# Weight places in the merge, step orders in the feed-forward part, and queues of the last stores in a hybrid DeltaNet and neighbourhood-attention layer

### What is the reference?

```python
def merge(o_dn, o_na, gt, w_pa, w_pb, w_out):
    g_a, g_b = jnp.split(jax.nn.sigmoid(gt), 2, axis=-1)
    return (g_a * (o_dn @ w_pa) + g_b * (o_na @ w_pb)) @ w_out

def swiglu(h, w1, w3, w2):                 # 1024 -> 2816 (twice) -> 1024
    return (jax.nn.silu(h @ w1) * (h @ w3)) @ w2

x = x + g1 * merge(o_dn, o_na, gt, w_pa, w_pb, w_out)
x = x + g2 * swiglu(modulate(x, norm2_g, sh2, sc2), w1, w3, w2)   # y_sample, y_prompt
```

### Which lines change?

Three things. (1) Merge: `pb_big` gets four places instead of two; three blocks are rounded during the attention's last pairs of heads and the fourth right behind it, block n + 4 after block n is finished, and the splits of `w_out` move to later steps. (2) FFN: in an up turn that follows an odd up turn ScalarE takes snap1 ahead of the B22 split of the tile before and the S4 and A22 splits of its own weights; around the joints between up and down turns VectorE and ScalarE do the same work in another order, and in the last round the transposes of a finished output tile come after three products of the next turn instead of one. (3) The last tile's latents are stored as soon as they are copied, and the last two context tiles are stored by ScalarE's queue.

```diff
-PB_HI = {PAIRS_OF_HEADS - 3: 0, PAIRS_OF_HEADS - 2: 1}
+PB_HI = {PAIRS_OF_HEADS - 3: 0, PAIRS_OF_HEADS - 2: 1, PAIRS_OF_HEADS - 1: 2}
+def early_snap(n):
+    return n > FIRST and TURNS[n - 1][0] == "up" and not even(n - 1)
...
-        pb_big = sb("pb_big", [P, 2, KP, P], merging, F32R)
+        pb_first = sb("pb_first", [P, 2, KP, P], merging, F32R)
...
+        pb_more = sb("pb_more", [P, 2, KP, P], merging, F32R)
+        pb_big = [t[:, i, :, :] for t in (pb_first, pb_more) for i in range(2)]
...
             def pb_hi_of(n):
-                if n >= 2:
-                    e.wait_ge(pb_mm, n - 1)
-                e.activation(pb_big[:, n % 2, :, :], pb_slot[n % 4], ACT.Copy).then_inc(pb_hi, 1)
+                if n >= 4:
+                    e.wait_ge(pb_mm, n - 3)
+                e.activation(pb_big[n % 4], pb_slot[n % 4], ACT.Copy).then_inc(pb_hi, 1)
...
+            pb_hi_of(3)
             for n in range(KD):                      # ScalarE, merge
-                if n + 2 < KD:
-                    pb_hi_of(n + 2)
-                if n in (1, 3):
-                    wo_hi_of(n // 2)
+                if n in (3, 4):
+                    wo_hi_of(n - 3)
                 e.wait_ge(y_sum, 2 * n + 2)
                 e.activation(y_big[:, n, :], ysum[:, n % 2, :], ACT.Copy).then_inc(y_hi, 1)
+                if n + 4 < KD:
+                    pb_hi_of(n + 4)
...
+            pb_lo_of(2)                              # VectorE, before the merge's loop
             na_lo_of(KP - 1)
+            pb_lo_of(3)
...
-                if n == 0:                           # VectorE, in the merge's loop
-                    pb_lo_of(2)
-                if 0 < n < KD - 2:
-                    pb_lo_of(n + 2)
-                if n in (2, 4):
-                    wo_lo_of(n // 2 - 1)
+                if 0 < n < KD - 3:
+                    pb_lo_of(n + 3)
+                if n in (5, 6):
+                    wo_lo_of(n - 5)
...
                 if kind == "up":                     # ScalarE, FFN
-                    keep("snap1", n)
+                    if not early_snap(n):
+                        keep("snap1", n)
...
                         hid_big(n, "D3")
+                        if not joint:
+                            keep("snap1", n + 1)
                         hid_big(n, "B22")
                         sum_big(n + 1, "S4")
                         plain_big(n + 1, "A22")
...
                     plain_big(n + 1, "A11")          # ScalarE, down turns
+                    sums_big(n + 1, "S1")
                 if q == len(ROUNDS) - 1 and g:
                     for s in range(2):
                         y_out(g - 1, s)
                 if n < LAST:
-                    sums_big(n + 1, "S1", "S2")
+                    sums_big(n + 1, "S2")
...
                             sum_small(n + 1, "S2")   # VectorE, an odd up turn before an up turn
+                            hidden(0, n)
                             hid_small(n, "D2")
-                        hidden(0, n)
-                        sum_down(n, "D4")
+                            sum_down(n, "D4")
+                        else:                        # before a down turn
+                            hidden(0, n)
...
                 if TURNS[n][1][1] == 0:              # VectorE, first down turn of a round
+                    sum_small(n, "S2")
                     result(n, "y11a")
-                    sum_small(n, "S2")
                     hid_small(n - 1, "D2")
+                    sum_down(n - 1, "D4")
                     hid_small(n - 1, "B21")
                     sum_small(n, "S3")
                     hid_small(n - 1, "D3")
+                    result(n, "y12a")
                     result(n, "y22b")
-                    result(n, "y12a")
                     sum_small(n, "S4")
                     hid_small(n - 1, "B22")
-                    result(n, "y11b")
                     plain_small(n, "A22")
                     hid_small(n - 1, "D4")
                     result(n, "y22a")
+                    result(n, "y11b")
...
-                if n < LAST:                         # VectorE, the other down turns
+                if TURNS[n][1][1] == 1:
+                    result(n, "y11b")
                     sum_small(n + 1, "S1")
-                result(n, "y11b")
-                if n < LAST:
+                    result(n, "y22a")
                     plain_small(n + 1, "A12")
-                result(n, "y22a")
...
                 product(n, "A11", a, True)           # TensorE, down turns
-                if q == len(ROUNDS) - 1 and g:
-                    for s in range(2):
-                        turn_y(g - 1, s)
                 product(n, "S1", x, True)
                 product(n, "S2", a, False)
+                if q == len(ROUNDS) - 1 and g:
+                    for s in range(2):
+                        turn_y(g - 1, s)
...
             def y_out(g, s):                         # SyncE
-                wait(dve_ff if (g, s) == (GD - 1, 1) else act_ff, f"y {g} {s}")
+                if (g, s) == (GD - 1, 1):
+                    wait(dve_ff, f"y {g} {s} latents")
+                else:
+                    wait(act_ff, f"y {g} {s}")
                 e.dma_start(A["y_sample"]...)
-                e.dma_start(A["y_prompt"]...)
+                if g < GD - 1:
+                    e.dma_start(A["y_prompt"]...)
...
+            for s in range(2):                       # ScalarE, at its end
+                if s:
+                    wait(dve_ff, f"y {GD - 1} 1")
+                else:
+                    wait(act_ff, f"y {GD - 1} 0")
+                e.dma_start(A["y_prompt"][0][:, c], yo[:, s, CT, :]).then_inc(st_y[s], 16)
```

More of the change, by code:

```diff
@@ L312, in pe_ff_steps @@
         final = kind == "down" and what[0] == len(ROUNDS) - 1
-        names.append(f"P1 {n}")
+        names += [f"{PRODUCT[o]} {n}" for o in OPERANDS[:3]]
         if final and what[1]:
             names += [f"turn {what[1] - 1} {s}" for s in range(2)]
-        names += [f"{PRODUCT[o]} {n}" for o in OPERANDS[1:]]
+        names += [f"{PRODUCT[o]} {n}" for o in OPERANDS[3:]]
     return names + [f"turn {GD - 1} {s}" for s in range(2)]
@@ L337, in act_ff_steps @@
             soon, later = ([], late) if n == FIRST else (late, [])
-            names += [f"snap1 {n}", *soon, f"A11 {n + 1}", f"s5 {n}", f"snap2 {n}", *later, f"S1 {n + 1}", f"silu0 {n}", f"S2 {n + 1}", f"A12 {n + 1}", *AT_LAST.get(n, ()), f"silu1 {n}"]
+            names += [*([] if early_snap(n) else [f"snap1 {n}"]), *soon, f"A11 {n + 1}", f"s5 {n}", f"snap2 {n}", *later, f"S1 {n + 1}", f"silu0 {n}", f"S2 {n + 1}", f"A12 {n + 1}", *AT_LAST.get(n, ()), f"silu1 {n}"]
             if even(n):
@@ L342, in act_ff_steps @@
             elif TURNS[n + 1][0] == "up":
-                names += [f"D2 {n}", f"S3 {n + 1}", f"D3 {n}", f"B22 {n}", f"S4 {n + 1}", f"A22 {n + 1}"]
+                names += [f"D2 {n}", f"S3 {n + 1}", f"D3 {n}", f"snap1 {n + 1}", f"B22 {n}", f"S4 {n + 1}", f"A22 {n + 1}"]
                 late = [f"B21 {n}", f"D4 {n}"]
@@ L350, in act_ff_steps @@
         if n < LAST:
-            names.append(f"A11 {n + 1}")
+            names += [f"A11 {n + 1}", f"S1 {n + 1}"]
         if q == len(ROUNDS) - 1 and g:
@@ L354, in act_ff_steps @@
         if n < LAST:
-            names += [f"{o} {n + 1}" for o in OPERANDS[1:]]
+            names += [f"{o} {n + 1}" for o in OPERANDS[2:]]
     return names + [f"y {GD - 1} 0"]
@@ L373, in dve_ff_steps @@
             elif TURNS[n + 1][0] == "up":
-                names += [f"sum D2 {n}", f"sum D3 {n}", w["S2"], f"D2 {n}", f"hid {n}", f"sum D4 {n}", w["S3"], w["S4"], w["A22"]]
+                names += [f"sum D2 {n}", f"sum D3 {n}", w["S2"], f"hid {n}", f"D2 {n}", f"sum D4 {n}", w["S3"], w["S4"], w["A22"]]
                 soon, late = [f"D3 {n}", f"B22 {n}"], [f"B21 {n}", f"D4 {n}"]
             else:
-                names += [f"sum D2 {n}", f"sum D3 {n}", f"hid {n}", f"sum D4 {n}"]
+                names += [f"sum D2 {n}", f"sum D3 {n}", f"hid {n}"]
                 soon, late = [], []
@@ L381, in dve_ff_steps @@
             u = n - 1
-            names += [f"y11a {n}", f"S2 {n}", f"D2 {u}", f"B21 {u}", f"S3 {n}", f"D3 {u}", f"y22b {n}", f"y12a {n}", f"S4 {n}", f"B22 {u}", f"y11b {n}", f"A22 {n}", f"D4 {u}", f"y22a {n}"]
+            names += [f"S2 {n}", f"y11a {n}", f"D2 {u}", f"sum D4 {u}", f"B21 {u}", f"S3 {n}", f"D3 {u}", f"y12a {n}", f"y22b {n}", f"S4 {n}", f"B22 {u}", f"A22 {n}", f"D4 {u}", f"y22a {n}", f"y11b {n}"]
             names += [w["A11"], w["S1"], f"y12b {n}", w["A12"], w["S2"], w["S3"], f"y21 {n}"]
             continue
-        for done, o in (("y11a", "A11"), ("y22b", None), ("y12a", "S1"), ("y11b", "A12"), ("y22a", None), ("y12b", "S2"), (None, "S3"), ("y21", "S4"), (None, "A22")):
+        usual = (("y11a", "A11"), ("y22b", None), ("y12a", "S1"), ("y11b", "A12"), ("y22a", None), ("y12b", "S2"), (None, "S3"), ("y21", "S4"), (None, "A22"))
```

(41 more changed lines are left out.)

### What does the profiler show before the change?

How to read it: one execution, slowest core, us unless ns; L and a number is a source line. 1 busy time by engine, 2 the same in 40 slices (tenths; PEclk the granted TensorE clock), 3 DMA queues, 4 the chain that set the end, 5 groups by cost and what they waited for, 6 DMA issues and landing times.

```text
span 1353.6 us, 26497 instructions
## 1 busy us (share of the span) xinstructions
PE 1321.7 (98%) x10170; PEld 1231.7 (91%) x10170; DVE 937.2 (69%) x2052; ACT 706.3 (52%) x1594; POOL 171.3 (13%) x161
## 2 busy tenths in 40 slices
PE   5999999999999999999999999999999999999998
PEld 3798999999999999999997888999999999999998
DVE  6566756666575666667436565767999689987995
ACT  4473736446373645547356554337564355534553
POOL 1001020202001020200032220000102400051012
PEclk7999999999999999999999999999999999999999
DMA  9653533223233333313427223622232333233223
GB/s 305 216 141 93 159 99 115 88 82 108 87 112 99 116 89 109 105 31 118 146 60 228 71 69 98 199 78 63 62 95 63 94 94 92 65 94 94 64 71 101
DMA packets 203635, 144.63 MB, mean 107 GB/s; under 512 B 9343, under 2 KB 188839, under 8 KB 203383
## 3 DMA queue, kind: packets, MB, share of 16 engines
q1 hardware_dynamic: 203511, 142.95, 35.3%
HBM read 126.77 MB, written 17.99 MB: 107 GB/s over the span
## 4 chain that ended last, share of the span: by engine, by line
PE 85%; DVE 7%; issue 2%; SPq 2%; DMA 2%; ACT 1%; POOL 0%; DVEq 0%; ACTq 0%; POOLq 0%
PE ps L1252 31%; PE ps L1818 22%; PE ps L1572 8%; PE ps L1445 3%; PE ps L1798 2%; PE ps L1505 2%; PE ps L1704 2%; PE ps L1419 1%; PE ps L1512 1%; PE ps L1451 1%; PE ps L1231 1%; PE ps L1672 1%; PE ps L1524 1%; PE ps L1777 1%; DMA W<-in_w_in 1%
## 5 line engine op out<-in xcount | busy, mean ns | idle before, releaser
L1252 PE MATMUL ps<-hT_r,WAH_r 128*128 128x320 f32 x912 | 227.5, 331 | 1.1 <-DVE W_r L2722 0.2
L1252 PE MATMUL ps<-xT_r,WAH_r 128*128 128x320 f32 x912 | 207.6, 309 | 0.0
L1252 PEld LDWEIGHTS ps<-hT_r,WAH_r 128*128 128x128 f32 x912 | 145.5, 189 | 20.6 <-issue 17.1
L1252 PEld LDWEIGHTS ps<-xT_r,WAH_r 128*128 128x128 f32 x912 | 152.8, 188 | 0.0
L1818 PE MATMUL ps<-d_part_r,W_r 128*128 128x320 f32 x660 | 137.4, 311 | 1.9 <-DVE xT L3199 1.1
L1252 PE MATMUL ps<-hT_r,W_r 128*128 128x320 f32 x592 | 133.9, 310 | 0.0
L1818 PEld LDWEIGHTS ps<-d_part_r,W_r 128*128 128x128 f32 x660 | 107.3, 188 | 3.9 <-DVE xT L3199 2.5
L1818 PE MATMUL ps<-t_big_r,W_r 128*128 128x320 f32 x380 | 107.9, 311 | 1.9 <-ACT naT L2417 1.9
L1818 PE MATMUL ps<-b_part,W_r 128*128 128x320 f32 x456 | 101.2, 309 | 0.0
L1252 PEld LDWEIGHTS ps<-hT_r,W_r 128*128 128x128 f32 x592 | 99.1, 189 | 0.0
L1252 PE MATMUL ps<-hT_r,naT_r 128*128 128x320 f32 x400 | 91.9, 311 | 5.7 <-DVE xT_r L2583 5.7
(11 more groups left out here) (456 smaller groups left out, 3309.3 us busy)
## 6 DMA issues: line engine op xcount, KB each, us to landing
oT<-in_ffn_w SPq DMA_DIRECT2D x44, 512.0 KB, 5.1
W<-in_w_in SPq DMA_DIRECT2D x36, 512.0 KB, 4.3
WAH<-in_w_ada SPq DMA_DIRECT2D x18, 1024.0 KB, 6.3
naT<-in_w_in SPq DMA_DIRECT2D x24, 512.0 KB, 4.0
ext_dram<-naT SPq DMA_DIRECT2D x28, 320.0 KB, 4.0
oT<-in_ffn_w SPq DMA_DIRECT2D x32, 256.0 KB, 3.8
tA<-ext_dram SPq DMA_DIRECT2D x16, 320.0 KB, 4.0
GCB<-gc_dram SPq DMA_DIRECT2D x7, 640.0 KB, 4.4
```

The source lines that it names most:

```text
L1252: m = e.matmul(ps[:, bank + b, 0:n], w[:, k, :], x[:, k, a:a + n], start=k == 0 and i == 0, stop=k == KD - 1 and i == 2, skip_group_check= ...
```

### How long did it take before?

| what | value |
|---|---|
| median of 3 runs | 1356.49 us (1356.38 to 1357.77) |
| profiled execution, its own time | 1355.8 us |
| span of its trace | 1353.6 us |
| TensorE matmuls, busy | 1321.7 us (98%) |
| TensorE weight loads, busy | 1231.7 us (91%) |
| VectorE, ScalarE, busy | 937.2 us (69%), 706.3 us (52%) |
| granted TensorE clock, mean | 0.992 of full speed |

### What was predicted before the run?

TensorE was taken to bound the kernel, busy 98% of the span; merge 3.8 + FFN 2.5 + end 0.5 = 6.8 us, so 1356.5 becomes about 1349.7 us, between 1346 and 1354.5.

### Faster or slower?

New time over old: 0.9947, so faster.

The changed kernel takes 1349.34 us (median of 5 runs, 1348.06 to 1350.24) against 1356.49 us: a ratio of 0.9947, 95% interval 0.9936 to 0.9958, so 7.2 us or 0.5% faster. The profiled execution took 1348.52 us, its span 1346.4 us; TensorE's matmuls are busy 1317.0 us of it.

A forecast was written before the change was run, and what follows sets the result against it.

The forecast's parts named there:

- the merge's term: Merge: with four places both the 2.0 us weight-load wait and some 1.8 us of slower matmuls go, 3.8 us.
- its 0.5: End: last latents stored without waiting for the 0.28 us context copy, last two small stores on a second queue: 0.5 us.
- the third column block: Merge, second branch: waits for VectorE's small part, whose weights ScalarE rounds only after TensorE reads the first place; 2.0 us.
- 1.8 us for matmuls behind the wait: Merge: 120 matmuls took 162 ns each against 147 undisturbed, granted clock averaging 0.95; four places should remove this.
- The later splits of its weights: Output projection: VectorE's later weight splits come in front of it, which has some slack; no cost in us given.
- 2.5 us of these 6: FFN: 2.5 us taken of 3.5 us waits for ScalarE's copies and 2.5 us for VectorE's sums; full lists hand back some.
- what was forecast of it: FFN, 7 odd turns followed by another up turn: early snapshot plausibly meets most of 3.5 us waits for ScalarE's copies.
- the wrong waits were counted: FFN joints: reordering meets part of the 2.5 us that weight loads wait, in 4 places, for VectorE's result sums.
- The feared hold-up of 1.4 us in each of seven turns: FFN: ScalarE waiting for TensorE's first product costs 9.8 us against 4.3 gained, about 1362 us; chance of slower 0.08.
- the last issue and its landing: End: these set the end of the span, so earlier latents and a second store queue give 0.5 us.

### Why was the prediction right in its sum and not in its parts?

**The sum.** 6.8 us were forecast and 7.2 measured. The main cause of the measured outcome is that TensorE no longer waits for the small parts of the second-branch weights in the merge: with the four places and the merge's new orders put in alone the kernel ran 2.7 us (1.4 to 3.9) faster, and the stretch of these matmuls fell from 29.5 us (traces with the old merge at full clock) or 30.3 us (the trace of before) to 26.7, and to 26.6 with the whole change. The second cause, of nearly the same size, is the FFN, 2.9 us shorter between the two traces: the early snapshot alone (ScalarE's copy of a turn's first product moved ahead) takes 1.5 us off it, the new orders at the joints alone 2.0. That the sum came so close is in part luck: 0.8 us of the merge's term hangs on a clock that did not fall in every trace, about half of the FFN's came from waits that were not counted, the end gave nothing of its 0.5, and another 0.5 between the two traces is scatter ahead of the merge.

**Merge, which wait.** The prediction said that the third column block waited because ScalarE could round it only after TensorE had read one of two places. The head of that chain is right, the waiting block is not: the third block began at 840.39 us, about 0.1 us late, and the 2.0 us stood in front of the fourth. In the timeline of the kernel before (VectorE and ScalarE):

```profile
839.64 0.69 DVE L2932 TENSOR_TENSOR W_r<-W,pb_big 128x512 fp32r<-128x512 f32 x1 [2.23 <-ACT pb_big L2238]
840.25 0.88 DVE L3031 SCALAR_TENSOR_TENSOR yB<-tA,ps 128x320 f32<-128x320 f32 x2
841.16 0.82 DVE L3037 TENSOR_TENSOR ysum<-yB,hT 128x640 f32<-128x640 f32 x1
842.02 0.74 ACT L2341 ACTIVATE y_big<-ysum 128x640 fp32r<-128x640 f32 x1 [2.51 <-DVE ysum L3037]
842.67 0.62 ACT L2238 ACTIVATE pb_big<-W 128x512 fp32r<-128x512 f32 x1
842.79 0.82 DVE L3043 TENSOR_TENSOR y_small<-ysum,y_big 128x640 fp32r<-128x640 f32 x1 [0.80 <-ACT y_big L2341]
...
843.53 0.88 DVE L3031 SCALAR_TENSOR_TENSOR yB<-tA,ps 128x320 f32<-128x320 f32 x2
844.45 0.82 DVE L3037 TENSOR_TENSOR ysum<-yB,hT 128x640 f32<-128x640 f32 x1
845.19 0.69 DVE L2932 TENSOR_TENSOR W_r<-W,pb_big 128x512 fp32r<-128x512 f32 x1
```

VectorE sat idle for 2.23 us until the third block was rounded, all of its list behind that came late, and the fourth block's remainder, last in this excerpt, was ready only at about 845.9, while TensorE had run out at 843.93. The Trainium skill's page "PSUM — Partial Sum Buffer" (section "Engine vs sequencer instructions") calls the queues of ScalarE and VectorE strict FIFOs. The trace agrees: `yB` of the first block, whose product had ended at 838.8, starts at 840.25, behind the remainder that waited.

So the wait had two halves. Four places with VectorE's old order for the remainders took 1.4 us off the merge (28.15 us against 29.54), and VectorE's new order on top of them another 1.5 (26.67). The new order with two places made the merge 4.2 us longer, since VectorE then waits 1.33 us per block for a rounding that stands behind ScalarE's `y_big`. For the fourth block even the rounding was late by ScalarE's list and not by the places: TensorE had finished the second block, whose place the fourth takes, by 840.39 us, and the rounding began at 842.67, behind `y_big`. That leaves a rival that no run tried: two places, with the roundings ahead of `y_big` in ScalarE's list and the remainders ahead in VectorE's.

**Merge, the clock.** The prediction added 1.8 us for matmuls behind the wait at 162 instead of 147 ns, taking the lower clock for a consequence of the wait. That is the step that failed in the merge. In two other traces, of kernels with the old merge and changes to the FFN alone, the same wait of 2.0 us was followed by full clock, and the stretch then took 29.5 us and not 30.3; in the trace with VectorE's new order and two places a wait of 2.01 us was followed by full clock too. Against the two full-clock traces with the old merge the change removes about 2.9 us; the remaining 0.8 of the 3.8 belongs to one execution's clock. The 2.7 us that the merge's part gave alone agree, though their interval, 1.4 to 3.9, does not rule out 3.8.

**Output projection.** The later splits of its weights were said to have slack. There is little left: TensorE waited 0.4 us at the start of the projection with the merge's part alone and 0.6 us in one trace with all of the change's orders, and not at all in the other. In the two traces with the wait the chain of waits runs back through a rounding of `w_out` and the last rounding of the second-branch weights to the load of those weights (6.6 and 6.9 us in the chain).

**FFN.** Two kinds of waits of the products were counted, 3.5 us for ScalarE's snapshots and 2.5 us for VectorE's result sums, and 2.5 us of these 6 were forecast to go; the FFN became 2.9 us shorter. The snapshot did what was forecast of it in the later rounds only, where five waits of some 0.22 us, 1.1 us in all, disappeared. In the first round 2.4 us were mostly not saved but handed on: with the snapshot alone the waits for ScalarE fell from 3.5 to 0.3 us and those for VectorE's C sums (partial sums of a hidden tile) rose from 0.2 to 2.1. At the joints the wrong waits were counted: those of the products for the result sums were 2.5 us before, 2.4 with the new orders at the joints alone and 2.6 with the whole change. What the joints took away, and the prediction put at nothing, are 1.2 us for which the transposes of an output tile had waited for such a sum and 0.4 of the 1.0 us for the remainders of the hidden tiles; alone they made the FFN 2.0 us shorter. So the size came out, but for the joints by another reason. The feared hold-up of 1.4 us in each of seven turns did not occur: with the snapshot alone the longest such wait was 0.2 us.

**End.** 0.5 us were forecast from storing the last latents sooner and the last context tiles on a second queue; nothing came. The prediction took the last issue and its landing as what sets the end. The last latents did leave 0.4 us sooner behind the last transpose, but the end is set by the bytes: with the changed kernel's store of one tile's latents cut by 197 KB, about 0.68 us at 290 GB/s, the end shrank from 4.31 to 3.73 us. The 0.1 us that are missing there have a place: in that trace the DMA engines fell to 6 GB/s for a moment behind the short store. The Trainium skill's page "DMA: Bandwidth & Descriptors" (section "Issuing engines are not separate DMA queues") says that copies started from several engines run on the same 16 DMA engines, and that starting them from more than one saves only sequencer time. The traces agree: two queues, and the same 4.31 us.

**What stays open.** The three parts timed alone (merge, snapshot, joints) multiply to 0.9963, which is 5.0 us, against 7.2 for the whole; with intervals of about 0.001 on each factor that gap may be scatter. The kernel before ran at 1355.2 and 1355.4 us in the later comparisons and at 1356.5 in the first; from the later ones the change would be 5.8 to 6.0 us. Whether the clock's dip, the scatter ahead of the merge or an interplay of the parts makes the difference was not settled.

### What carries over to other kernels?

A chain of waits names its head and its tail: follow it to the instruction that was released last, and then ask which steps stand between in the in-order list of each engine, because a buffer and a list may each hold only half of the wait, and moving one without the other can cost more than it gives. When a wait for one engine is taken away, look at how busy the other helpers are at that very place: here one at over 98% took the wait over. A stage can come out at the forecast size for another reason, so compare its waits row by row, before and after, and not only their sum. Before splitting last stores over queues or advancing the last of them, look whether the DMA engines are idle between the first store and the end; if they are full, only an earlier first store or fewer bytes move the end.

### What did the runs show of the hardware?

TensorE's granted clock fell to a mean of 0.66 over 5 us behind a 2.0 us wait of the weight loads in one trace (a mix of its two levels, 1.2 and 2.4 GHz), and stayed at 1.00 behind the same wait in two others and behind one of 2.01 us in a third; with only these rows it cannot be said when a wait brings the clock down. The slow stretch cost less than its 120 matmuls suggest, 0.8 us of span and not 1.8, mainly because two later waits of 0.36 us did not occur behind it. The granted clock at the start of the program differs from trace to trace, though no edit touches that part: a mean of 0.91 over the first 120 us in three traces, in which the merge's long piece of matmuls began at 835.95 to 836.49 us, and 0.93 or 0.94 in five, in which it began at 834.37 to 835.12. The last 0.66 MB left at some 290 GB/s whether one or two queues issued them.
